# Mixture-of-experts loop: the place of the gate and up weight split in each block's work on ScalarE and VectorE

**Profile.** The page is one execution under the profiler, slowest core; times in us unless marked ns, Lnnn a source line. Parts: engine busy times, 40 slices in busy tenths (PEclk is TensorE's granted clock), DMA queues, the critical chain, the costliest instruction groups (busy, mean ns, idle before and its releaser), DMA issues. The chain is left out here.

```text
span 2406.2 us, 43465 instructions
## 1 busy us (share of the span) xinstructions
PE 2238.4 (93%) x12706; PEld 1791.9 (74%) x12707; DVE 1198.8 (50%) x2074; ACT 971.1 (40%) x1740; POOL 457.5 (19%) x520
## 2 busy tenths in 40 slices
PE   6999799999999989999999899999999999999980
PEld 2444466999999989995557488888888878788760
DVE  2422485111232223122557356567777767677855
ACT  2201486111111102111320346567667666677752
POOL 0000100000000000000000124335555354454440
PEclk9999898999999999999999999999999999999995
DMA  9420000111211101116310667889888988898966
GB/s 362 160 100 0 16 1 19 48 39 42 72 45 44 44 1 53 44 35 220 127 60 1 270 226 240 251 270 304 284 287 304 304 287 286 272 299 288 316 176 251
DMA packets 140764, 387.65 MB, mean 161 GB/s; under 512 B 21004, under 2 KB 80980, under 8 KB 113060
## 3 DMA queue, kind: packets, MB, share of 16 engines
q1 hardware_dynamic: 109268, 302.56, 34.1%
q0 software_dynamic: 30032, 79.16, 14.1%
q10 hardware_dynamic: 1408, 5.21, 0.5%
HBM read 350.46 MB, written 70.07 MB: 175 GB/s over the span
## 5 line engine op out<-in xcount | busy, mean ns | idle before, releaser
L1901 DVE TENSOR_TENSOR ex_wgu_lo<-ex_stage_gu,ex_wgu_hi (+1 forms) x256 | 296.7, 1221 | 81.1 <-ACT ex_wgu_hi L1820 79.5
L1751 PE MATMUL ex_pgu<-ex_wgu_hi,ex_xT_hi 128*128 (+1 forms) x784 | 318.3, 406 | 11.5 <-DVE ex_xT_lo L1913 10.9
L1751 PE MATMUL ex_pgu<-ex_wgu_hi,ex_xT_lo 128*128 (+1 forms) x784 | 310.1, 396 | 0.0
L1751 PE MATMUL ex_pgu<-ex_wgu_lo,ex_xT_hi 128*128 (+1 forms) x784 | 309.8, 395 | 0.0
L1820 ACT CAST ex_wgu_hi<-ex_stage_gu (+1 forms) x256 | 249.5, 1047 | 44.6 <-DMA ex_stage_gu<-in_w_exp_up 26.1
L1674 POOL DMA_INDIRECT sum_rows<-ex_y,ex_index_scatter x98 | 166.9, 1703 | 393.3 <-issue 314.6
L886 PE MATMUL cv_ph<-fourth_r,cv_split 128*128 128x272 f32 x1536 | 225.3, 289 | 4.0 <-DVE cv_split L935 4.0
L886 PEld LDWEIGHTS cv_ph<-fourth_r,cv_split 128*128 128x128 f32 x1536 | 205.8, 189 | 4.1 <-DVE cv_split L935 4.1
L1688 POOL DMA_DIRECT2D ex_rows<-h_rows x2 | 1.1, 548 | 1057.0 <-issue 1057.0
L411 PE MATMUL qk_pp<-early_late,hT 128*128 128x512 f32 (+1 forms) x432 | 191.4, 596 | 0.0
L1751 PEld LDWEIGHTS ex_pgu<-ex_wgu_hi,ex_xT_hi 128*128 128x128 f32 x784 | 149.1, 190 | 44.6 <-issue 9.3
(11 more groups left out here) (294 smaller groups left out, 4007.7 us busy)
## 6 DMA issues: line engine op xcount, KB each, us to landing
ex_stage_gu<-in_w_exp_gate SPq DMA_DIRECT2D x64, 1024.0 KB
ex_stage_gu<-in_w_exp_up SPq DMA_DIRECT2D x64, 1024.0 KB
ex_stage_dn<-in_w_exp_down SPq DMA_DIRECT2D x64, 1024.0 KB
fourth<-in_w_ada SPq DMA_DIRECT2D x24, 1024.0 KB, 9.0
w_ahead<-in_w_in SPq DMA_DIRECT2D x24, 512.0 KB, 3.8
early_late<-in_w_in SPq DMA_DIRECT2D x16, 512.0 KB, 3.8
early_late<-in_w_in SPq DMA_DIRECT2D x3, 2048.0 KB, 14.1
n_work<-in_x_prompt POOLq DMA_DIRECT2D x8, 512.0 KB, 9.4
```

The source lines that it names most:

```text
L1751: last = pe.matmul(pgu[:, :], xT[a][:, k, :], w, start=(k == 0 and (a, c) == PASSES[0]), stop=(k == KT - 1 and (a, c) == PASSES[-1]))
L1901: dve.tensor_tensor(gu_piece(1, slot, q), gu_raw(slot, q), gu_piece(0, slot, q).bitcast(F32), ALU.subtract).then_inc(gu_lo, 1)
```

**Old kernel.**

- time, median of 3: 2415.46 us (2410.94 to 2423.35)
- profiled execution: 2407.97 us, span 2406.2 us
- TensorE matmul busy: 2238.4 us (93%)
- VectorE busy: 1198.8 us (50%)
- ScalarE busy: 971.1 us (40%)
- GpSimd busy: 457.5 us (19%)
- DMA: 387.65 MB in packets, mean 161 GB/s

**Task.**

```python
N_EXPERTS = 64; TOP_K = 8; D_EXPERT = 256; DISPATCH_BLOCK = 128

def swiglu(x, w_gate, w_up, w_down):
    return (jax.nn.silu(x @ w_gate) * (x @ w_up)) @ w_down

def routed_experts(h, top_idx, top_w, w_gate, w_up, w_down):
    ...
    def expert_block(args):
        e, tok_b, wt_b = args
        xb = h_pad[tok_b]
        return swiglu(xb, w_gate[e], w_up[e], w_down[e]) * wt_b[:, None].astype(h.dtype)

    yb = lax.map(expert_block, (block_e, tok.reshape(n_blocks, DISPATCH_BLOCK), wt.reshape(n_blocks, DISPATCH_BLOCK)))
    return jnp.zeros((n + 1, d), h.dtype).at[tok].add(yb.reshape(-1, d))[:n]
```

**Change tried.** In each step of the loop the split of the gate and up weights (`split_gu` under its branch) moves behind the output copies and the h copy on ScalarE, and behind the h subtraction on VectorE. The split of the down weights stays where it was, now right behind it. The starting code ahead of the loop, the other engines and all waits stay as they were.

```diff
@@ -1875,12 +1875,12 @@
                         sigmoid(b + 1)
                         if not last:
                             columns(b + 2)
+                        y_out(o, b, landed)
+                        hiddens(b + 1)
+                        if not last:
                             later = table(act, self.blk_split, b + 2, NE - 1)
                             with act.If(later >= 1):
                                 split_gu(later, later % 2)
-                        y_out(o, b, landed)
-                        hiddens(b + 1)
-                        if not last:
                             following = table(act, self.blk_split, b + 1, NE - 1)
                             with act.If(following >= 1):
                                 split_dn(following, following % 2)
```

**Predicted.** The prediction took TensorE to bound the expert loop: 30 steps at 1.5 us of stall make 45 us, less 3 us for earlier scatters, giving 2458 us, slower, with a range of 2430 to 2482 us.

**Effect.** Slower: a run takes 2.0% more time than it did.

| | before | after |
|---|---|---|
| time, median | 2413.2 us (2406.97 to 2423.35, 4 runs) | 2462.35 us (2460.04 to 2464.6, 4 runs) |
| ratio, after to before | | 1.0199, 95% interval 1.0162 to 1.0237 |
| profiled execution, its span | 2407.97 us, 2406.2 us | 2464.6 us, 2462.8 us |

The account below looks back on a forecast made before the run.

Parts of the forecast that it names:

- TensorE is the bound and the weights themselves are in time: Expert loop: TensorE busy all 50.00 us from 1650 to 1700 us; a delay costs only beyond the slack before a matmul.
- one-split steps absorb the shift: In loop steps with one split, the 2.5 us delay of VectorE's split falls into idle time and costs nothing.
- VectorE, and not ScalarE, is late: In steps splitting down weights too, VectorE's two splits run into the next block's SiLU and columns, stalling TensorE about 1.5 us.
- 2.5 us later: VectorE's gate and up split starts 2.9 us later; without h's 0.42 us subtraction behind it, 2.5 us is left.
- The number of steps: Steps splitting both kinds of weights: 30, from 98 blocks and 64 experts with at most two blocks each.
- The price of one: Each step that also splits down weights: about 1.5 us of TensorE stall, 45 us over 30 steps.
- 1.0 us of slack: Before the change, first half of xT_lo done at 1899.54 us, gate matmul starts at 1900.57: 1.0 us to spare.
- What was given back: Across the loop, y's copies come earlier, so the scatters start earlier: 3 us taken back.
- strongest case for the other side: Late in the loop the scatter chain makes TensorE's waits; earlier copies remove some 15 us: 2400 us, chance of faster 0.06.

**Why the prediction was right, and which terms were off.**

**The cause.** The expert loop has 97 steps, one for each block but the last, and 35 of them split gate and up weights of one expert and down weights of another. The change made the kernel 49 us (2.0%) slower because in each of these steps VectorE now stands idle until h is ready and then has about 7 us of splits ahead of the next block's SiLU. TensorE, which had no idle time there, stands still for that SiLU, and once it has stopped it starts the gate matmuls behind it late as well. The waits of TensorE that the profile lists under VectorE's SiLU and columns went from 8.6 us to 56.7 us. With the gate and up split moved in these 35 steps alone the kernel took 2475.5 us, against 2425.5 us with the same branches and no split moved. With the whole change in place and only VectorE's down split put behind the next SiLU and columns it took 2427.9 us, where the change as made took 2462.35 us.

**That TensorE is the bound and the weights themselves are in time: right.** Before, TensorE was busy for every one of 50 us from 1650 to 1700 us. After, no wait of TensorE for the moved split shows.

**That one-split steps absorb the shift: right.** An interval is the time from one sigmoid of ScalarE to the next, one for each step. Steps that split only gate and up keep a median interval of 9.49 us (9.47 before), and their 27 intervals sum to 0.3 us above 9.48 us each (5.7 before). Moving the split in these steps alone gave 2432.9 us, but a control with the same table read and branch and nothing moved gave 2425.5 us. By their ratios they are 6 us apart, and the 95% intervals overlap (1.0069 to 1.0103 and 1.0036 to 1.0084). Without that control the run would have been read as a cost of the later split.

**That VectorE, and not ScalarE, is late: right for the larger part.** The prediction had VectorE's splits end 2.5 us later and run into the next SiLU and columns. The size is right: from the sigmoid of a two-split step to VectorE's SiLU behind its splits it was 10.44 us in the kernel before (first two rows) and is 12.98 us in the kernel after (third row, and 1788.30 us for the SiLU), 2.54 us more:

```profile
1745.33 0.38 ACT L1840 ACTIVATE ex_s<-ex_pgu 128x256 f32<-128x256 f32 x1 [2.49 <-PE ex_pgu L1751]
1755.77 0.47 DVE L1919 SCALAR_TENSOR_TENSOR ex_s<-ex_s,place_w,ex_pgu 128x256 f32<-128x256 f32 x1
...
1775.32 0.39 ACT L1840 ACTIVATE ex_s<-ex_pgu 128x256 f32<-128x256 f32 x1 [0.73 <-PE ex_pgu L1751]
```

ScalarE's sigmoid is late as well, by 1.1 us, behind its down casts. With VectorE's down split out of the way and ScalarE left late, 31.4 of the 38.2 us that the change had added went away over 50 intervals of the first part of the loop. The remaining 6.8 us over 15 two-split steps, 0.45 us each, are the most that ScalarE's lateness can have cost there. The Trainium skill, in "DVE: scalar operands, raw-bit mode, write accounting and state across instructions", section 5 (Flops that outlive an instruction), calls VectorE's queue one in-order queue. This case's trace agrees: the sigmoid was done at 1786.27 us and the SiLU started at 1788.30 us, when the down split ahead of it ended.

**The number of steps: 35, not 30.** The prediction counted 98 blocks and 64 experts with at most two blocks each. In the trace 35 steps split both kinds: the first expert has four blocks and five others have three, which leaves 37 with one. The last two of these have no such step, as too few experts follow them.

**The price of one: 1.5 us forecast, about 2.2 us found, and from other gaps than the one priced.** In the regular part of the loop a two-split step and the step behind it take 10.6 us and 10.4 or 10.8 us, where 2 x 9.48 us stood before: 2.0 to 2.4 us. In three of the first 15 such pairs the clock fell besides, and the mean over these 15 is 38.2 / 15 = 2.5 us. The prediction took 1.0 us of slack off the 2.5 us, at the gate matmul that uses the columns. But TensorE stops ahead of that, at the transposes of h, which use the SiLU, and then has a second gap. At 1788.23 the last down matmul starts and at 1789.29 the first transpose of h, 1.06 us instead of the 0.24 us of an undisturbed step; the next gap is 1.14 us instead of 0.14 us. That is 1.82 us, where the rows list 0.66 + 0.64 = 1.30 us of idle time. The profile puts the second gap down to the columns, but the half of them that the gate matmul first needs was done at about 1789.8 us (half of 1.28 us from 1789.15), 0.6 us before it started. In steps that end a turn of the kernel's two-step loop that gap is 1.55 us and the half is done 1.0 us ahead. So the slack of the columns, from which the 1.5 us was worked out, does not set the price; that 1.5 came near 2.2 is partly luck. What fills the second gap seems to be TensorE's own read of a table and, in those steps, the end of the loop's turn, as these stand there in its program; no run tried it alone. The rows of the undisturbed step of the kernel after:

```profile
1799.58 0.40 PE L1770 MATMUL ex_py<-ex_wdn_hi,ex_hT_lo 128*128 x1
1799.82 0.39 PE L1758 MATMUL ex_ph<-con,ex_s 128*128 128x128 f32 x2
1799.96 0.48 PE L1751 MATMUL ex_pgu<-ex_wgu_hi,ex_xT_hi 128*128 x1
```

**What was given back: 3 us forecast, far more found, and not shown to be by the earlier copies.** By 35 x 2.2 us the loop would be 77 us longer, and some 5 us more for the steps at a lower clock; it is 55 us longer. By parts, in us above 9.48 us a step (step 1 left out, in which the change took 1.6 us more):

| steps of the loop | two-split steps in it | before | after |
|---|---|---|---|
| 2 to 51 | 15 | 0.4 | 38.6 |
| 52 to 88 | 13 | 15.7 | 27.8 |
| 89 to 97 | 7 | 16.9 | 20.4 |

In the middle part the change pays its full price (13 x 2.2 = 28.6 us), and the 15.7 us of stalls that the kernel before had there are gone. In the last nine steps, where both kernels run at some 11 to 12 us a step, the delay costs only 3.5 us. The kernel before had rows such as these, of ScalarE:

```profile
ACT ex_wgu_hi L1820 <- DMA ex_stage_gu<-in_w_exp_up: 26.1, 12, 5.9
ACT ex_y L1836 <- DMA sum_rows<-ex_y,ex_index_scatter: 15.0, 7, 3.5
```

After, the second row is gone and the first is 15.3 us, and the control with the late order and one more branch lacks the second row too. The prediction's strongest case for the other side (2400 us) had earlier copies of y remove some 15 us of such waits. The waits did go, but earlier copies alone do not remove them. With VectorE's down split put behind the next SiLU, y's copies keep the place that the change gave them, and there ScalarE waited 62.7 us for scatters to land; steps 52 to 97 took 488.5 us, against 468.7 us before and 484.3 us with the change as made. Another reading is that the slower steps of the changed kernel leave the scatters, gathers and weight loads more time. No run here separates the two.

So the time, 2458 us forecast and 2462.35 us measured, came out close with the mechanism right in the main: VectorE's two splits run into the next block and TensorE stops. Three terms were off: too few steps, too low a price, priced at the wrong wait, and too little given back. The first two and the third lie on opposite sides, and that they cancel to within 5 us is luck.

**What to carry to other kernels.**

When two helper engines feed a saturated TensorE in order, moving work behind a wait for TensorE's own output is free only in steps whose queue has room for the idle gap that this makes. Look at the fullest step, not at the mean load (VectorE was busy for 38.76 of 50 us here and yet late): subtract the gap from the slack ahead of each output that TensorE needs next, the earliest first. Where a test needs one more branch, run the branch alone as a control; where several consecutive waits appear, price them by the starts of the matmuls and not by the idle times listed, and check that the output named was not ready long before.

**What the runs showed of the hardware.**

**A table read and a branch that skips its body took up to about 1 us of ScalarE's queue.** In a down-only step of the kernel before, ScalarE's down cast behind a taken path started 0.28 us after h's cast; in the kernel after, where the branch on the gate and up table is skipped between the two, 1.33 us. The first row below is of the kernel before, the others of the kernel after:

```profile
1901.76 2.00 ACT L1825 CAST ex_wdn_hi<-ex_stage_dn  x2 [0.28 <-issue]
...
1789.83 0.37 ACT L1844 CAST ex_hT_hi<-ex_ph 128x256 fp32r<-128x256 f32 x1 [0.58 <-PE ex_ph L1758]
1791.53 2.00 ACT L1825 CAST ex_wdn_hi<-ex_stage_dn  x2 [1.33 <-issue]
```

The kernel before with such a read and branch on both engines was 14 us slower (1.006). The Trainium skill, in "Advanced Engine Details and Errata", Control Flow Timing, gives about 108 ns for a compare-and-branch. The 1.05 us measured here is for the pair, with the read of the table in it, and is far above that; for such a pair the measurement decides. No run separates the read from the branch, nor says how much of such a pair hides behind running work elsewhere: at the place behind the columns it cost nothing (2461.43 us against 2462.35).

**Behind two short stalls the clock fell in some steps.** In the kernel after, the granted clock was 0.97 from 1500 to 1550 us, where before it was 1.00. It was 0.50 from 1513 to 1515 us. In the step after the two waits that begin at about 1510.4 us the gate matmuls start 0.43 us apart, and then 0.23 us again:

```profile
1500.00:1550.00 50.00, 48.09 (x226) 39.55 (x225) 29.65 (x40) 30.05 (x46) 22.58 (x25) 0.97 0.77 241
1513.00:1515.00 2.00, 2.00 (x5) 1.62 (x6) 0.18 (x1) 1.47 (x2) 0.93 (x4) 0.50 1.00 369
...
1511.14 1.28 DVE L1913 TENSOR_TENSOR ex_xT_lo<-ex_pt,ex_xT_hi 128x512 fp32r<-128x512 f32 x2
1511.28 0.51 PE L1758 MATMUL ex_ph<-con,ex_s 128*128 128x128 f32 x2 [0.86 <-DVE ex_s L1922]
1512.83 0.79 PE L1751 MATMUL ex_pgu<-ex_wgu_hi,ex_xT_hi 128*128 x1 [1.04 <-DVE ex_xT_lo L1913]
1513.42 0.63 PE L1751 MATMUL ex_pgu<-ex_wgu_lo,ex_xT_hi 128*128 x1
1513.85 0.63 PE L1751 MATMUL ex_pgu<-ex_wgu_hi,ex_xT_lo 128*128 x1
...
1516.49 0.40 PE L1751 MATMUL ex_pgu<-ex_wgu_hi,ex_xT_hi 128*128 x1
1516.73 0.39 PE L1751 MATMUL ex_pgu<-ex_wgu_lo,ex_xT_hi 128*128 x1
```

A granted clock of 0.50 and of 1.00 are the two levels, 1.2 and 2.4 GHz, that the Trainium skill names in "TensorE: Matmul & The Clock Gate", What's actually happening. The interval of that step is 12.3 us, where its likes at full clock take 10.4 to 10.8 us. Three of the first 15 such steps took 12.3 us or more; in the kernel before, the 50 intervals of that part sum to 0.4 us above 9.48 us each, so it had no such step there. That the fall belongs to the stalls is read from where it stands, behind both of them; most steps with the same two stalls kept the full clock, and no run here tried it alone.
